# One decoder-layer step: index keys loaded per sequence by three engines, convolution taps on VectorE from PSUM, softplus moved among the value reads

### What is the reference?

```python
p = rms_norm(x) @ w_in                     # q/k/v/z/beta/decay, DSA q/k/v, index q/k/weights, memory q, gates
# branch A: gated DeltaNet
y = sum(w[i] * xc[:, i:i + T] for i in range(4));  y = silu(y)      # causal convolution on q, k, v
g = -exp(a_log) * softplus(a + dt_bias)
# branch B: sparse attention; the sample has 8 sequences with 8 pages of 128 cached keys each
ki_past = cache_ki[layer, page_table].reshape(Bd, past, IDX_DIM)    # pages gathered by a table
sc = index_scores(qi, ki_all, wi);  _, idx = top_k(sc, n_sel)       # top 256 of 1025 keys (prompt: top 64 of 256)
o = sparse_attend(q, cache_k[phys, off], cache_v[phys, off], valid)
# branch C: attention into 256 memory tokens
x += (sum_n sigmoid(gate_n) * (o_n @ w_branch[n])) @ w_out
x += moe(rms_norm(x))                      # top 4 of 32 experts
```

### What does the change do?

- Index keys: the loops over sequences are unrolled. ScalarE now issues the 8 pages of sequence 0, ahead of its first norm; GpSimd those of sequences 1 to 3 (before: 0 to 3); SyncE those of 4 to 7, one sequence ahead of each of the weight pieces 1 to 4 (before: all ahead of piece 4). Each sequence has a semaphore of its own, for which TensorE waits at that sequence.
- VectorE's conversion of the constants (two copies and 20 small operations) moves from before the index keys to after the prompt's selection, and the 15 rounds of the sample's selection move behind the preparation of the attention queries.
- Convolution: ScalarE copies each projected tile once, scaled by the fourth tap; VectorE adds the three others straight from PSUM, and the tiles alternate between banks 7 and 2. The attention output moves from bank 2 to columns 256 to 383 of bank 6, and a wait for its reader moves ahead of the transposes.
- After the loop: the last mask and its products on TensorE come ahead of the fifth z tile; four memory-value steps, the first gate tile and the first branch tile fill the time of the sample's softmax; the softplus (three activations and eight VectorE operations) comes after it, between the value reads of sequences 0 and 1.

```diff
-        def load_index_keys(eng, b, done):
+        def load_index_keys(eng, b):
             for j in range(NPAGES):
-                page = eng.value_load(ptab[0:1, bass.DynSlice(b * NPAGES + j, 1)], min_val=0, max_val=NPOOL - 1)
+                page = eng.value_load(ptab[0:1, b * NPAGES + j:b * NPAGES + j + 1], min_val=0, max_val=NPOOL - 1)
-                eng.dma_start(A[:, bass.DynSlice(Z0 + 2048 + b * 512 + pos * 64, 64)],
+                eng.dma_start(area(Z0 + 2048 + b * 512 + pos * 64, 64),
                               cache_k_idx[0, bass.DynSlice(page, 1)].rearrange("o p n -> (o p) n"))\
-                    .then_inc(S(done), 16)
+                    .then_inc(S(f"index_keys{b}"), 16)
...
             for i, (name, src, w) in enumerate(pieces):
-                if i == RING_SLOTS:
+                if 1 <= i <= RING_SLOTS:
                     sp.wait_ge(S("ptab_loaded"), 16)
-                    with sp.Fori(NS // 2, NS) as b:
-                        load_index_keys(sp, b, "idx_late_loaded")
+                    load_index_keys(sp, 3 + i)
...
             pool.wait_ge(S("ptab_loaded"), 16)
-            with pool.Fori(0, NS // 2) as b:
-                load_index_keys(pool, b, "idx_loaded")
+            for b in range(1, 4):
+                load_index_keys(pool, b)
...
-            def conv_taps(t):
-                pool.wait_ge(S("tap_evac"), 4 * t + 4)
-                for i in range(3):
-                    s = 3 - i
-                    ins = pool.tensor_tensor(conv[:, t, s:NP], conv[:, t, s:NP], taps[:, i, 0:NP - s], ALU.add)
-                    if i < 2:
-                        link(ins)
-                    else:
-                        ins.then_inc(S("taps_ready"), 1)
...
-                if 3 <= u < 15:
-                    conv_taps(u - 3)
...
+            act.wait_ge(S("ptab_loaded"), 16)
+            load_index_keys(act, 0)
             act.wait_ge(S("x_loaded"), 32)
             act.wait_ge(S("ident_ready"), 1)
...
             act.dma_start(memv_prompt[0, 0].rearrange("(a p) h d -> p a (h d)", p=P), mv).then_inc(S("act_stored"), 16)
+            act.wait_ge(*after("Qm_ready", 1))
             for h in range(4):
                 act.wait_ge(*after("mkT_ps", h + 1))
...
                 act.wait_ge(S("att_o"), i + 1)
-                ob = bank[2]
+                ob = bank[6][:, 256:384]
...
             def conv_evac(t):
                 act.wait_ge(S("proj_done"), QKV0 + t + 1)
-                if t:
-                    act.wait_ge(S("taps_ready"), t)
-                for i in (3, 0, 1, 2):
-                    act.activation(conv[:, t, :] if i == 3 else taps[:, i, :], bank[7][:, 0:NT], ACT.Copy,
-                                   scale=svT[:, 16 + i * 12 + t:17 + i * 12 + t]).then_inc(S("tap_evac"), 1)
-                act.activation(rawtail[:, t, :], bank[7][:, NP - 3:NT], ACT.Copy).then_inc(S("proj_evac"), 1)
+                b = bank[(7, 2)[t % 2]]
+                act.activation(rawtail[:, t, :], b[:, NP - 3:NT], ACT.Copy).then_inc(S("proj_evac"), 1)
+                act.activation(conv[:, t, :], b[:, 0:NT], ACT.Copy, scale=svT[:, 52 + t:53 + t]).then_inc(S("w3_ready"), 1)
             def conv_tanh(t):
...
             for i in range(len(heads_it)):
-                if i >= 2 and i % 2 == 0:
-                    conv_evac(i // 2 - 1)
                 keys_out(2 * i)
                 exp_it(i)
                 if i >= 1:
                     out_it(i - 1)
+                if i >= 2 and i % 2 == 0:
+                    conv_evac(i // 2 - 1)
                 keys_out(2 * i + 1)
-                if i >= 4 and i % 2 == 0:
-                    conv_tanh(i // 2 - 2)
+                if i >= 3 and i % 2 == 1:
+                    conv_tanh((i - 3) // 2)
                 if i == SM_IT:
                     act.wait_ge(*after("sm_nmax", 1))
                     signal(act.activation(Sm, Sm, ACT.Exp, bias=mx2[:, 1:2], accum_out=mx2[:, 2:3]), "sm_exp")
...
             z_tanh(3)
+            act.wait_ge(*after("sa_nmax", 1))
+            signal(act.activation(S64[0:64, :], S64[0:64, :], ACT.Exp, bias=mx1[0:64, 1:2], accum_out=mx1[0:64, 2:3]), "sa_exp")
             act.wait_ge(S("proj_done"), Z_FIRST + 5)
             act.activation(proj[0:8, BE, :], bank[(Z_FIRST + 4) % NPROJ][0:8, 0:NT], ACT.Tanh, scale=0.5).then_inc(S("ba_evac"), 1)
             act.activation(proj[0:8, AA, :], bank[(Z_FIRST + 4) % NPROJ][32:40, 0:NT], ACT.Copy).then_inc(S("ba_evac"), 1)
-            act.wait_ge(*after("smv_step", 8))
+            act.wait_ge(*after("smv_step", 4))
             signal(act.activation(vout, bank[5][:, :], ACT.Copy), "smv_out")
+            gate_tanh(0)
             act.wait_ge(S("ssq_ps"), 2)
             signal(act.activation(nrec, both(6), ACT.Sqrt, bias=eps[:, :]), "nroot_ready")
+            def sample_values_out(b):
+                act.wait_ge(*after("sv_step", b + 1))
+                signal(act.activation(vout[:, (b % 2) * 256:(b % 2) * 256 + 256], bank[2 + 2 * (b % 2)][:, 0:256], ACT.Copy),
+                       "sv_rest" if b else "sv_first")
+            sample_values_out(0)
             act.wait_ge(S("small_loaded"), 64)
             act.wait_ge(*after("dtx_ready", 1))
             link(act.activation(dtx[0:8, :], dtx[0:8, :], ACT.Exp, scale=-1.0))
-            link(act.activation(dtx[0:8, :], dtx[0:8, :], ACT.Ln, bias=1.0))
-            signal(act.activation(alog[0:8, 0:1], alog[0:8, 0:1], ACT.Exp), "softplus_ready")
-            act.wait_ge(*after("sa_nmax", 1))
-            signal(act.activation(S64[0:64, :], S64[0:64, :], ACT.Exp, bias=mx1[0:64, 1:2], accum_out=mx1[0:64, 2:3]), "sa_exp")
-            for b in range(NS):
-                act.wait_ge(*after("sv_step", b + 1))
-                signal(act.activation(vout[:, (b % 2) * 256:(b % 2) * 256 + 256], bank[2 + 2 * (b % 2)][:, 0:256], ACT.Copy), "sv_out")
+            link(act.activation(alog[0:8, 0:1], alog[0:8, 0:1], ACT.Exp))
+            signal(act.activation(dtx[0:8, :], dtx[0:8, :], ACT.Ln, bias=1.0), "softplus_ready")
+            for b in range(1, NS):
+                sample_values_out(b)
                 gate_tanh(b)
...
                         wait_piece(pe, nm)
-                    if t:
-                        pe.wait_ge(S("tap_evac"), 4 * t)
-                        pe.wait_ge(S("proj_evac"), QKV0 + t)
+                    if t >= 2:
+                        pe.wait_ge(S("taps_ready"), t - 1)
+                        pe.wait_ge(S("proj_evac"), QKV0 + t - 1)
                 w = piece_view(nm)
                 for k in range(4 * half, 4 * half + 4):
-                    last = mm(bank[7][:, 0:NT], w[:, k, c:c + P], hT[:, k, :], k == 0, k == KD - 1)
+                    last = mm(bank[(7, 2)[t % 2]][:, 0:NT], w[:, k, c:c + P], hT[:, k, :], k == 0, k == KD - 1)
                 if half:
...
             pe.wait_ge(*after("Qdi_ready", 8))
-            pe.wait_ge(S("idx_loaded"), 16 * 32)
-            pe.wait_ge(S("idx_late_loaded"), 16 * 32)
-            pe.wait_ge(S("consts_ready"), 1)
             pe.wait_ge(S("proj_evac"), n_proj["idx"])
             for b in range(NS):
                 if b >= 2:
                     pe.wait_ge(*after("kiT_ready", b - 1))
+                pe.wait_ge(S(f"index_keys{b}"), 16 * NPAGES)
                 for g in range(4):
                     last = tr(bank[4 + b % 2][:, g * P:(g + 1) * P], idxc[:, b * 4 + g, :], P)
...
             mm(bank[3][0:32, 0:1], Qdi[0:64, 7, :], proj[0:64, IK, NP + 7:NP + 8], False, True).then_inc(S("sidx_scores"), 1)
+            pe.wait_ge(S("consts_ready"), 1)
             mm(bank[4][0:32, 0:8], head32[0:4, :], proj[0:4, IW, NP:NT])
...
                 project_half(i // 2, i % 2)
                 nk = width(heads_it[i]) // P
                 pe.wait_ge(S("att_p"), i + 1)
+                if i:
+                    pe.wait_ge(S("att_out"), i)
                 for c in range(nk):
                     last = tr(bank[6][:, c * P:(c + 1) * P], smx[:, i % 2, c * P:(c + 1) * P], P)
                 last.then_inc(S("att_pT_ps"), 1)
                 sample_step(2 * i + 1)
                 pe.wait_ge(S("att_pT"), i + 1)
-                if i:
-                    pe.wait_ge(S("att_out"), i)
                 for c in range(nk):
                     if kind == "mem":
-                        last = mm(bank[2][:, 0:P], mv[:, c, h * P:(h + 1) * P], pts[:, i % 2, c * P:(c + 1) * P],
+                        last = mm(bank[6][:, 256:384], mv[:, c, h * P:(h + 1) * P], pts[:, i % 2, c * P:(c + 1) * P],
                                   c == 0, c == nk - 1)
                     else:
                         u, kv = (h // 2) % 2, h // 2
-                        last = mm(bank[2][u * 64:u * 64 + 64, 0:P], vtok[:, c, kv * 64:kv * 64 + 64],
+                        last = mm(bank[6][u * 64:u * 64 + 64, 256:384], vtok[:, c, kv * 64:kv * 64 + 64],
...
             pe.wait_ge(*after("PTm_ready", 1))
+            pe.wait_ge(S("taps_ready"), 12)
```

(160 more changed lines are left out.)

### What did one profiled run look like?

One profiled execution on the slowest core, in us unless ns is written; L12 is line 12 of the kernel. 1 busy time (PEld: TensorE's weight loads), 2 busy tenths in 40 slices (PEclk: granted clock), 3 DMA queues, 4 the chain that ended last, 5 costly groups with the idle time before them and its releaser, 6 DMA issues.

```text
span 1668.6 us, 24373 instructions
## 1 busy us (share of the span) xinstructions
PE 1506.6 (90%) x8890; PEld 731.3 (44%) x8890; DVE 541.4 (32%) x1164; ACT 246.3 (15%) x534; POOL 166.6 (10%) x300
## 2 busy tenths in 40 slices
PE   5597889979898879899999999999999999999997
PEld 4373655557687758433333333233323333233233
DVE  2278555521453332322222222222222222221223
ACT  2011445310110010210101010010110100100102
POOL 4300355333030010000000000000000000000000
PEclk9798999979999869899999999999999999999999
DMA  8524244435412111899999999999999999999994
GB/s 269 196 77 168 78 141 150 171 122 132 127 48 103 30 33 51 341 419 418 418 416 419 418 417 419 416 418 419 416 418 418 417 419 416 419 418 417 419 416 171
DMA packets 110281, 483.65 MB, mean 290 GB/s; under 512 B 15013, under 2 KB 16653, under 8 KB 77448
## 3 DMA queue, kind: packets, MB, share of 16 engines
q1 hardware_dynamic: 97744, 450.58, 67.4%
q0 software_dynamic: 11072, 30.65, 6.2%
q10 hardware_dynamic: 1408, 1.66, 0.3%
HBM read 478.86 MB, written 4.08 MB: 289 GB/s over the span
## 4 chain that ended last, share of the span: by engine, by line
PE 45%; DMA 20%; SPq 19%; DVE 9%; issue 4%; ACT 1%; POOL 1%; POOLq 1%; DVEq 0%; ACTq 0%
PE bank L971 42%; DMA arena<-in_w_gate_up_dram 18%; SPq L472 8%; SPq L461 7%; PE bank L974 3%; DMA arena<-in_w_down_dram 2%; SPq L465 1%; DVE arena L1852 1%; SPq L413 1%; DVE top L1851 1%; SPq L411 1%; SPq L455 1%; POOLq L593 1%; DVE arena L1935 1%; DVE arena L1844 0%
## 5 line engine op out<-in xcount | busy, mean ns | idle before, releaser
L971 PE MATMUL bank<-arena 128*64 128x512 f32 (+12 forms) x7622 | 1362.2, 457 | 87.7 <-DMA arena<-in_w_gate_up_dram 26.1
L971 PEld LDWEIGHTS bank<-arena 128*64 128x64 f32 (+7 forms) x7622 | 614.0, 153 | 747.2 <-issue 490.1
L2303 DVE TENSOR_TENSOR arena<-arena,bank 128x528 f32<-128x528 f32 x132 | 84.1, 699 | 339.2 <-PE bank L971 339.2
L974 PE MATMUL bank<-ident,arena 128*128 128x128 f32 (+6 forms) x824 | 139.1, 293 | 51.9 <-DMA arena<-in_cache_k_idx_dram 17.3
L974 PEld LDWEIGHTS bank<-ident,arena 128*128 128x128 f32 (+6 forms) x824 | 94.6, 146 | 155.8 <-issue 118.0
L926 ACT ACTIVATE arena<-bank 128x512 f32<-128x512 f32 x33 | 19.7, 597 | 599.4 <-PE bank L971 599.4
L2289 DVE TENSOR_SCALAR arena<-bank 128x512 f32<-128x512 f32 x32 | 22.1, 692 | 198.8 <-PE bank L971 198.8
L2284 DVE COPY arena<-bank 128x264 f32<-128x264 f32 x32 | 13.9, 433 | 159.3 <-PE bank L974 159.3
L943 ACT ACTIVATE arena<-bank 128x512 f32<-128x512 f32 x32 | 19.1, 597 | 208.5 <-PE bank L971 208.5
L594 POOL DMA_DIRECT2D arena<-in_cache_v_dram x64 | 34.8, 543 | 52.7 <-issue 52.0
L594 POOL DMA_DIRECT2D arena<-in_cache_k_dram x64 | 34.7, 542 | 45.5 <-issue 45.5
(11 more groups left out here) (320 smaller groups left out, 604.5 us busy)
## 6 DMA issues: line engine op xcount, KB each, us to landing
arena<-in_w_gate_up_dram SPq DMA_DIRECT2D x256, 1024.0 KB, 20.6
arena<-in_w_down_dram SPq DMA_DIRECT2D x128, 1024.0 KB, 24.8
arena<-in_w_in_dram SPq DMA_DIRECT2D x12, 2048.0 KB, 9.4
arena<-in_cache_k_dram POOLq DMA_DIRECT2D x64, 128.0 KB, 2.3
arena<-in_cache_v_dram POOLq DMA_DIRECT2D x64, 128.0 KB, 2.3
arena<-in_cache_mem_k_dram POOLq DMA_DIRECT2D x8, 512.0 KB, 5.8
arena<-in_w_mem_kv_dram SPq DMA_DIRECT2D x2, 2048.0 KB, 17.2
arena<-in_w_branch_dram SPq DMA_DIRECT2D x2, 2048.0 KB, 8.9
```

What stands on the lines that cost most here:

```text
L971: return pe.matmul(out, lhsT, rhs, start=start, stop=stop, **kw)
L974: return pe.transpose(out, in_, ident[0:m, 0:m])
L2303: ve.tensor_tensor(at, at, both(SPREAD_AT[c]), ALU.add).then_inc(S("y_added"), 1)
```

### How fast was the old version?

| | before |
|---|---|
| median of 3 runs | 1670.09 us |
| profiled execution | 1670.24 us, span 1668.6 us |
| busy: TensorE, VectorE, ScalarE, GpSimd | 1506.6, 541.4, 246.3, 166.6 us |
| mean granted TensorE clock | 0.96 of full |

### Faster or slower?

The kernel now needs 1.6% less time.

The changed kernel takes 1643.59 us (median of four runs, 1640.44 to 1645.17) against 1670.09 us: a ratio of 0.9839, 95% interval 0.9822 to 0.9856, or 26.5 us less. The forecast was 1643 us. The profiled execution has a span of 1642.7 us against 1668.6, so 25.9 us are to be found in the two traces.

The account below looks back on a forecast made before the run. Up to about 480 us TensorE and chains of waits bound the kernel, and the experts' weight stream passes savings on one for one. Savings of 9 + 5 + 13 = 27 us give about 1643 us, range 1630 to 1658 us.

Parts of the forecast that it names:

- its three gains: Savings forecast for the index-key stage (9 us), the attention loop (5 us) and the stretch after the loop (12 plus 3 us).
- its losses: Costs set against the gains, such as 2 us after the loop for GpSimd's value-page issues closer on TensorE's heels.
- Index keys, 9 forecast: Start to first head: TensorE's 17.3 us wait for the last pages goes as loads spread out; 9 us saved net.
- The delay: Kernel start: ScalarE issues 8 pages ahead of its first norm, which starts everything about 8 us later.
- The clock: Index-key pause: TensorE's clock, 0.50 there, should stay up, worth about 3 us more.
- VectorE's conversions and the earlier attention work: Around the selection: 6.35 us of conversions move where VectorE sets the pace; 3 us of attention work on TensorE offsets them.
- Attention loop, 5 forecast: Attention loop: 7.7 us of waits for ScalarE's copies of bank 7 go; 5 us saved after some is given back.
- VectorE's three more operations a tile: Attention loop: these sit in VectorE's chain with the softmax and give back some of the 7.7 us.
- Behind the loop, 15 forecast: After the loop: 7.4 and 5.8 us waits (mask, softmax) nearly covered, 12 us saved; clock of 0.59 recovers, 3 more.
- 2 forecast as given back: After the loop: GpSimd's page issues for the values, closer on TensorE's heels, take back 2 us, leaving 13.
- The slower side: Start delayed 12 us or more, each of 24 heads stalled about 1 us, fillers only moving waits: 1678 us; chance 0.04.

### Why was the prediction right, though its terms were off in both directions?

The forecast of 1643 us met the measured 1643.59 us, but that it came so close is luck: its three gains were put too low by 4.4, 2.8 and 3 us, and its losses too low by some 11 us, the waits for value pages above all. Nearly all of the 26 us was won before 420 us, and the largest cause is the index keys: with that part alone put back (loops, two queues, one wait for all keys) the kernel took 1658.5 us, 14.9 more. The relief of ScalarE in the attention loop is worth about 7 more (6.9 us when it was given to the kernel before). That leaves 4.7 us for everything behind the loop, where the new order won 18.0 us, the value reads gave back 12.5 and dips of the clock, one new and one gone, cost 0.8 on balance. These are read from the two traces; no run put the new order back alone.

**Index keys, 9 forecast, 13.4 measured at the first attention head.** The forecast had the 17.3 us wait go because the loads were spread over three queues, and ScalarE's page issues delay the start. The wait vanished, the clock stayed up, and the start was later. The delay was put at 8 us, from SyncE's looped 1.38 us a page and the norm's start at 8.82 us; it was 4.9, because ScalarE issued its eight pages in 7.81 us and began at 4.51 us, while the inputs were still on their way. The clock, now 1.00 where it had stood at 0.50 (1.2 GHz) after 17 us of idleness, gave 2.1 us against 3. VectorE's conversions and the earlier attention work cost 1.3 us together against 3. The 6.35 us that the forecast took for the conversions hold nine other operations besides; the conversions run from 61.29 to 66.72 us, 5.4 us, and 4.0 us of VectorE's waits ahead of the first head went against them. But the spread, which the forecast gave as the reason, is not what mattered: with the loads in their old places, but unrolled and with a wait per sequence, the scoring ended only 0.4 us later, and the kernel took 1645.4 us. In the loops SyncE took 1.38 us a page, unrolled in that run 1.24, so its last issue ended some 4 us earlier; the rest comes with TensorE beginning on the first sequence without the last. The two were not run apart.

**Attention loop, 5 forecast, 7.8 measured, by another cause.** The forecast named TensorE's 7.7 us of waits for the PSUM bank into which the tiles are projected. With two banks in turn given to the kernel before, those waits were gone and the kernel took 1671.9 us against 1669.7, no less. They were the shadow of another: ScalarE waited 8.3 us in all for GpSimd's additions, at the four copies of a tile, which stand ahead of the softmax exponential in its program, and so the normalised scores came late. With a second buffer for the copies besides, the loop was 7.5 us shorter and the kernel took 1662.0 us against 1668.9. In the changed kernel ScalarE makes one copy, behind the exponential, that waits for no addition; that removes the same delay, though the fewer copies and the new order were not run apart. That VectorE's three more operations a tile would give some back did not come: TensorE's waits in the loop for VectorE's copies of the transposed scores fell from 4.4 to 1.5 us.

**Behind the loop, 15 forecast, 18.0 measured, and then 2 forecast as given back where 12.5 were.** The give-back is the term that failed in size. The reordering covered the 7.4 and 5.8 us waits for the mask and for the sample's softmax and kept the clock up. But the value reads then waited 10.4 us for pages and lost the clock behind the longest wait (0.50 from 365 to 370 us). The forecast had one cause, GpSimd's page issues closer on TensorE's heels, and priced it as if only the paces differed a little (they are 9.1 us a sequence against TensorE's 8.4); three of the four waits, 3.0 us together, are of that size. It missed that the old distance also hid a collision, which makes the fourth, 7.5 us long. SyncE's 2 MB of branch weights fill the DMA engines for some 15 us (a share of 1.05 from 355 to 360 us and of 1.02 from 360 to 365); cache pages issued beside it took up to 9.5 us to land instead of 2.3. The same load ran among the cache pages before too, where one took 10.8 us to land, without a wait, as they were early. The Trainium skill, page "DMA: Bandwidth & Descriptors", section "Queues, rings and completion order", says that each DMA engine takes the queue rows that have work in turn, a packet at a time; by that rule a cache page shares the engines with a bulk load of another queue, and the landing times here agree. With 24 of the 64 cache pages on SyncE, ahead of that load, the kernel took 1630.6 us and no page wait was left. With the branch load held back by a few steps, still on its old queue, the long wait moved with it (7.7 us, two sequences later) and the kernel took 1647.6 us.

**What a long wait costs in clock differs from one execution to the next.** Behind waits of 7.5, 7.7 and 8.5 us the value read took 3.68 us instead of 1.95 each time. The tile products after it took 5.61 us in the changed kernel, as at full clock, 7.45 us with the branch load held back and 7.86 us with the keys' loads in their old places. What sets the moment at which the clock comes back was not tried.

**What no term had:** a clock dip of TensorE right behind the loop, while it was busy (0.50 from 283 to 286 us), cost 1.7 us. It came in every changed kernel that was traced and in the one with two banks alone, and not in the kernel before nor in the one with two banks and a second buffer, at the same products in the same order and with the DMA engines as full (a share of 1.0). Its cause was not tried and stays open. Another 0.8 us were won where the clock dipped in the kernel before (0.78 from 460 to 465 us) and stayed at 1.00 in the changed one; why, is open too.

The slower side, with 12 us lost at the start and 1 us per head, had no part of it come true. Its 1678 us was given without a sum; with 5 us saved at the start, 24 us lost in the loop against the 7.7 saved and nothing gained behind it, its terms come to about 1681.

### What carries over to other kernels?

Before a wait is priced, ask what the engine that ends it was itself waiting for. Here freeing the buffer that TensorE waited for gained nothing, as the engine that empties it was late for a reason of its own, and moving that engine's wait behind its urgent work gained 7.5 us while the wait itself stayed nearly as long (7.1 us). When work is pulled ahead, compare the lead of every prefetch with the longest other load that will run beside it, not only the two paces; a lead of one or two steps that a bulk load eats shows up as one long wait. For gathered loads, try a semaphore per consumer step and unrolled issues before spreading them over more queues: together the two carried 14.1 of the 14.5 us here.

### What did the runs show of the hardware that I had not expected?

- Issuing one page load (register load of the page number included) took 0.98 us on ScalarE's queue, 1.14 on GpSimd and 1.0 to 1.3 on SyncE, unrolled; in a loop 1.38 on SyncE and 1.27 on GpSimd.
- A 128 KB page landed 2.3 us after its issue when little else ran, and up to 9.5 us after it (10.8 in the kernel before) beside a 2 MB load in four DMAs from another queue.
- TensorE's clock stood at 0.50 for some 3 us in the z projection, behind sixteen products of one column each, in a stretch in which it was busy throughout (0.60 in the mean of 283 to 287 us); the kernel before ran the same stretch at 1.00.
